# Hybrid decoder layer: the order of ScalarE's work between two head groups

### What does this kernel compute?

```python
def ssd_chunked(x, dt, a, bm, cm):
...
    xdt = x * dt[..., None]
...
    a_cum = jnp.cumsum(a_dt, axis=-1)
    decay_mat = jnp.exp(segsum(a_dt))
    cb = jnp.einsum('bclgn,bcsgn->bgcls', cm, bm)
    y_diag = jnp.einsum('bgecls,bcsgep->bclgep', cb[:, :, None] * decay_mat, xdt)
    decay_states = jnp.exp(a_cum[..., -1:] - a_cum)
    states = jnp.einsum('bclgn,bgecl,bclgep->bcgepn', bm, decay_states, xdt)
...
def ssd_mixer(z, xbc, dt_raw, conv_w, conv_b, dt_bias, a_log, d_skip, norm_w):
...
    xbc = jax.nn.silu(causal_depthwise_conv(xbc, conv_w, conv_b))
...
    y = ssd_chunked(xs, dt, a, bm, cm) + d_skip.astype(f32)[:, None] * xs.astype(f32)
    y = y.reshape(b, s, SSM_D_INNER) * jax.nn.silu(z.astype(f32))
```

### What does the change do?

ScalarE's work in the seam is put in another order. The first low mask (`am_low(0)`) moves from behind SiLU of z into the end of the loop's pass n = 6. For this the low masks get a place of their own, the space of the third and fourth raw tiles of x, which is free once these tiles are stored; the store of the third tile gets its own semaphore. The two copies of B and the second mask now come ahead of SiLU of z. The eviction of the unit u0+10 comes behind the first state copy, and the split of the weight block u0+13 that went with it comes behind the third state copy, ahead of `am_low(2)`. On SyncE's queue the load back of x (`x_back`) comes behind the loads of one more weight block.

```diff
-        xraw = sb("xraw", [P, 4, T], c=ph12)
+        raw = ExitStack()
+        xraw = sb("xraw", [P, 4, T], c=raw)
+        raw.close()
+        raw_front = sb("raw_front", [P, 2, T], c=ph12)
+        mask_low = sb("mask_low", [P, 2, T], F32R, ph12)
...
-        amask_lo = [pT[1][:, T * i:T * (i + 1)].rearrange("p (h n) -> p h n", h=4) for i in range(2)]
+        amask_lo = [mask_low[:, i, :].rearrange("p (h n) -> p h n", h=4) for i in range(2)]
...
-                                 xraw[32 * a:32 * (a + 1), q, :].rearrange("i (b n) -> i b n", n=32)).then_inc(xt_stored, 16)
+                                 xraw[32 * a:32 * (a + 1), q, :].rearrange("i (b n) -> i b n", n=32)).then_inc(xt2_stored if q == 2 else xt_stored, 16)
...
-                sp.wait_ge(xt_stored, 256 * (g + 1))
+                sp.wait_ge(xt_stored, 192 * (g + 1))
+                sp.wait_ge(xt2_stored, 64 * (g + 1))
...
                     if q == 1:
                         x_out(g, 2)
                         x_out(g, 3)
+                    if q == 2:
                         x_back(g)
...
-                def evac_gate(u, dst):
+                def evac_gate(u, dst, following=True):
...
-                    hi(u + 3)
+                    if following:
+                        hi(u + 3)
...
-                def evac_late(q):
+                def evac_late(q, following=True):
...
-                        evac_x(g + 1, q)
+                        evac_x(g + 1, q, following)
...
-                        evac_gate(u0 + OX + q, gate_tile(4 + q))
+                        evac_gate(u0 + OX + q, gate_tile(4 + q), following)
...
                     if k == 0:
                         act.wait_ge(adt_split, 1)
+                        act.wait_ge(xt2_stored, 64 * (g + 1))
+                    if k == 1:
+                        act.wait_ge(xt_stored, 192 * (g + 1))
...
                         hi(u0 + OQ + q)
+                    if n == 6:
+                        am_low(0)
                     if n < 7:
                         scale_widest(n + 1)
...
                 out_half(3)
-                act.wait_ge(g_rel, u0 + OX)
-                nc.scalar.activation(zs[:, :, :], zs[:, :, :], ACT.Silu).then_inc(z_ready, 1)
-                am_low(0)
-                evac_late(0)
-                o_out(1)
                 act.wait_ge(t_rel, tau_of(g, K_BT))
                 for q in range(2):
                     tau, par = T_(K_BT + q)
...
-                am_low(1)
-                seg_e(0)
-                if g:
-                    act.wait_ge(z_stored, 256 * g)
-                for c in range(3):
-                    if c == 1:
-                        seg_e(1)
+                def state_high(c):
                     tau, par = T_(K_ST + c)
                     t_wait(tau)
                     dst = state[:, 0, :] if c == 0 else stc[:, c - 1, :]
                     nc.scalar.activation(dst, tb[par][:, :], ACT.Copy).then_inc(t_rel, 1)
+                am_low(1)
+                act.wait_ge(g_rel, u0 + OX)
+                nc.scalar.activation(zs[:, :, :], zs[:, :, :], ACT.Silu).then_inc(z_ready, 1)
+                if g:
+                    act.wait_ge(z_stored, 256 * g)
+                state_high(0)
+                evac_late(0, False)
+                o_out(1)
+                seg_e(0)
+                state_high(1)
+                seg_e(1)
+                state_high(2)
+                hi(u0 + 13)
                 am_low(2)
                 am_low(3)
                 evac_late(1)
```

More of the change, by code:

```diff
@@ L303, in program @@
         conv_done, xc_ready, xs_ready = sem("conv_done"), sem("xc_ready"), sem("xs_ready")
-        x_turned, xt_stored = sem("x_turned"), sem("xt_stored")
+        x_turned, xt_stored, xt2_stored = sem("x_turned"), sem("xt_stored"), sem("xt2_stored")
         x_landed = [sem(f"x_landed{i}") for i in range(2)]
```

### Where does the old version spend its time?

One profiled execution on the slowest core, in us unless ns is written; L12 is line 12 of the kernel. 1 busy time (PEld: TensorE's weight loads), 2 busy tenths in 40 slices (PEclk: granted clock), 3 DMA queues, 4 the chain that ended last, 5 costly groups with the idle time before them and its releaser, 6 DMA issues.

```text
span 1222.2 us, 16210 instructions
## 1 busy us (share of the span) xinstructions
PE 1206.3 (99%) x5941; PEld 1005.7 (82%) x5941; DVE 852.0 (70%) x1573; ACT 641.4 (52%) x1193; POOL 87.1 (7%) x78
## 2 busy tenths in 40 slices
PE   7999999999999999999999999999999999999998
PEld 6998887888878887888788888888888888888887
DVE  6526898899899988999783533334788888884321
ACT  5615788678786879687866532224423323232210
POOL 1000001400051002400120000000000000000000
PEclk9999999999999999999999999999999999999999
DMA  7712243235412542144319333343233332334240
GB/s 209 199 35 70 70 104 86 52 90 107 107 44 71 112 105 61 52 103 104 104 36 317 113 104 104 104 141 121 66 104 94 96 104 86 104 96 135 98 137 35
DMA packets 230148, 124.65 MB, mean 102 GB/s; under 512 B 85197, under 2 KB 209717, under 8 KB 230069
## 3 DMA queue, kind: packets, MB, share of 16 engines
q1 hardware_dynamic: 228167, 120.40, 35.2%
q10 hardware_dynamic: 1902, 3.21, 0.7%
HBM read 110.99 MB, written 12.58 MB: 101 GB/s over the span
## 4 chain that ended last, share of the span: by engine, by line
PE 92%; ACT 3%; DVE 3%; DMA 1%; issue 1%; SPq 0%; ACTq 0%; DVEq 0%
PE g L682 16%; PE g L684 16%; PE g L683 16%; PE g L745 4%; PE g L747 4%; PE g L746 4%; PE t L675 4%; PE s L882 3%; PE ob L898 3%; PE s L1045 2%; PE s L1043 2%; PE s L1044 2%; PE t L804 1%; PE t L1045 1%; PE g L1044 1%; PE g L1045 1%
## 5 line engine op out<-in xcount | busy, mean ns | idle before, releaser
L1116 ACT ACTIVATE w_high<-wraw 128x1024 fp32r<-128x1024 f32 x175 | 184.5, 1059 | 286.7 <-DMA wraw<-in_ffn_w_up 135.8
L1667 DVE TENSOR_TENSOR w_low<-wraw,w_high 128x1024 fp32r<-128x1024 f32 x174 | 218.3, 1257 | 121.6 <-ACT w_high L1116 119.0
L682 PE MATMUL g<-hT_hi,w_high 128*128 128x512 f32 x360 | 156.4, 434 | 1.1 <-DVE hT_lo L1673 1.1
L684 PE MATMUL g<-hT_hi,w_low 128*128 128x512 f32 x360 | 141.2, 392 | 0.0
L683 PE MATMUL g<-hT_lo,w_high 128*128 128x512 f32 x360 | 140.7, 391 | 0.0
L682 PE MATMUL g<-h2T_hi,w_high 128*128 128x512 f32 x352 | 137.4, 390 | 0.2
L683 PE MATMUL g<-h2T_lo,w_high 128*128 128x512 f32 x352 | 137.0, 389 | 0.0
L684 PE MATMUL g<-h2T_hi,w_low 128*128 128x512 f32 x352 | 137.0, 389 | 0.0
L745 PE MATMUL g<-w_high,hT_hi 128*128 128x512 f32 x224 | 95.2, 425 | 0.0
L747 PE MATMUL g<-w_high,hT_lo 128*128 128x512 f32 x224 | 88.3, 394 | 0.0
L746 PE MATMUL g<-w_low,hT_hi 128*128 128x512 f32 x224 | 87.8, 392 | 0.0
(11 more groups left out here) (354 smaller groups left out, 2514.8 us busy)
## 6 DMA issues: line engine op xcount, KB each, us to landing
wraw<-in_w_in SPq DMA_DIRECT2D x140, 256.0 KB, 3.1
wraw<-in_ffn_w_up SPq DMA_DIRECT2D x88, 256.0 KB, 3.2
wraw<-in_ffn_w_down SPq DMA_DIRECT2D x44, 256.0 KB, 3.0
wraw<-in_w_proj_b SPq DMA_DIRECT2D x32, 256.0 KB, 3.2
yT_lo<-spill SPq DMA_DIRECT2D x6, 1024.0 KB, 9.9
spill<-xraw SPq DMA_DIRECT2D x64, 64.0 KB, 2.6
xcx<-spill SPq DMA_DIRECT2D x8, 512.0 KB, 4.2
wraw<-in_w_proj_a SPq DMA_DIRECT2D x16, 256.0 KB, 3.3
```

The source lines that it names most:

```text
L682: nc.tensor.matmul(gb[par][:, :], w, hi, start=k == 0, stop=False)
L684: return nc.tensor.matmul(gb[par][:, :], wl, hi, start=False, stop=last)
L1116: nc.scalar.activation(whi[slot_of(u)][:, :, :], wraw[u % 2][:, :, :], ACT.Copy).then_inc(w_hi, 1)
L1667: V.tensor_tensor(wlo[slot_of(u)][:, :, :], wraw[u % 2][:, :, :], whi[slot_of(u)][:, :, :].bitcast(F32), ALU.subtract).then_inc(w_lo, 1)
```

### How long did it take before?

| | |
|---|---|
| time, median of 3 runs | 1223.42 us |
| profiled execution: its time, its span | 1223.88 us, 1222.2 us |
| TensorE (PE) busy | 1206.3 us, 99% |
| VectorE (DVE) busy | 852.0 us, 70% |
| ScalarE (ACT) busy | 641.4 us, 52% |
| GpSimd (POOL) busy | 87.1 us, 7% |
| chain that ended last | PE 92%, ACT 3%, DVE 3%, DMA 1%, issue 1% |

### Did it help?

The edit hardly moved the run time (+0.17%).

| | before | after |
|---|---|---|
| time, median of 22 runs each | 1223.49 us | 1225.58 us (1225.28 to 1227.27) |
| ratio to the kernel before | | 1.0017, 95% interval 1.0010 to 1.0023 |
| span of the profiled execution | 1222.2 us | 1224.1 us |
| TensorE busy | 1206.3 us | 1205.5 us |

What follows compares the result with a forecast made beforehand. TensorE, busy 99% of the span, was taken to bound the kernel. Over four seams, 0.7 us added wait less 0.45 us gain gave 4 x (0.7 - 0.45) = +1.0 us, so 1224.4 us; range 1221.6 to 1226.8.

Steps and rivals of the forecast that it cites:

- The wait that was to be added: Third segment product of each seam: TensorE waits about 0.7 us for the third mask, behind the moved 1.04 us split.
- The gain set against it: First states product of each seam: TensorE gains about 0.45 us, not 1.5, since VectorE's first scaled x is also needed.
- ScalarE's holds: In the four seams, TensorE's waits for the first low mask, 4.0 us, and the copies of B, 1.9 us.
- GpSimd's slowing of the first one: First scaled x on VectorE: GpSimd, released by the earlier first segment product, may slow it; no size given.
- way to slower: Slowed VectorE products leave no gain; later exponentials delay the fifth masked product, +0.8 us a seam, 1226.6 us; slower 0.23.
- the likeliest case: Whole kernel: no change within 0.2%, 1224.4 us, chance 0.60.
- the forecast of +1.0: Sum over the four seams, 4 x (0.7 - 0.45) = +1.0 us.
- the second seam might win more: Second seam, where the wait was longest: more may be won; no size given.

### Why the prediction came out as it did

The prediction was 1224.4 us, no change within 0.2%, with the time leaning to slower; measured were 1225.58 us, 1.0017 times the kernel before. The wait that was to be added, behind the third state copy, is the main cause and was foreseen. The gain set against it came out near its forecast by luck, and two parts were not in the sum.

**Main cause.** The split of a weight block, 1.05 us on ScalarE, was moved to a place where TensorE waits for what comes behind it: between the third state copy, which itself waits for TensorE, and the third low mask. That costs 3.28 us at the third segment products of the four seams and 0.69 us at the fifth masked products. With that split alone moved into ScalarE's wait for the first states product, the kernel takes 1221.46 us instead of 1225.58, and it is faster than before (0.9977).

**The gain that did not come.** The prediction said that taking away ScalarE's holds, 5.9 us of TensorE's waits, would win little, since the first states product needs VectorE's first scaled x as well. That it waits there is shown: 4.65 us were won at the first segment product and 2.55 us lost again at the states product just behind it. But the size, 0.45 us a seam, rested on a misread row. Three VectorE products in 3.60 us were taken for 1.20 us each, so the first seemed ready near 208.4 us. In fact the first took 0.69 us and was ready at 207.89; the other two, begun while GpSimd was at work, took 1.5 us each. GpSimd's slowing of the first one was named in the prediction only as something that might come on top. It did come: GpSimd, released by the earlier segment product, made that product 1.30 us long, ready at 208.47, near where the misreading had put it. With GpSimd held back until it was made, the first states product of the first seam came about 0.9 us earlier than before the change, and the kernel took 1223.08 us instead of 1225.58. A right reading without the slowing would have made the sum 4 x (0.7 - 0.9) = -0.8 us, a forecast of faster. So GpSimd's overlap is the second cause, 2.5 us; without it and without the split in the third mask's way the kernel takes 1218.82 us (0.9954). Against the 0.45 us a seam that were forecast, 0.35, 1.01, 0.26 and 0.48 us were measured.

**The term that was too small.** For the third mask 0.7 us a seam were predicted, and 0.80 to 0.85 us measured. TensorE's recorded idle time there is 0.65 us, but before the change the product started 0.19 us ahead of the modelled end of the one before it (216.97 against 217.16), since products overlap, and a wait takes that away as well.

**The term left out of the sum.** The later split also makes the later exponentials late, and with them VectorE's chain of masked products. The prediction had this only in its way to slower. It happened in the likeliest case too, about 0.21 us in three seams and 0.05 us in the fourth. VectorE had no room there before: in the first seam the operand was made at 228.80 us and the product began at 228.95, and after the change 229.54 and 229.69, the same 0.15 us apart. Four times 0.12 us at the mask and 0.69 us here, less the 0.3 us by which the gain was larger than predicted, make 0.9 of the 1.1 us that the change cost beyond the forecast of +1.0; the rest is not placed.

**The part that was not priced.** The change also lets x be loaded back behind one more weight block. The prediction only said that the second seam might win more. In fact the parts of the change stand so: the first mask in the last attention unit alone gives 1.0000 of the time before; with the order of loads as well 0.9980 (1221.62 us); with the new order on ScalarE as well, which is the whole change, 1.0017. With the order of loads alone undone the changed kernel takes 1229.17 us. With the old order of loads a weight block comes 0.65 to 0.70 us late in the second seam, in the kernel before as well, and with the loads alone undone 0.49 us in the third too. With the first mask moved, ScalarE's SiLU and VectorE's products then follow late, GpSimd slows one VectorE product more, and TensorE waits up to 2.8 us ahead of one states product. So the second seam won more than the others, 1.01 us, only because the order of loads was changed with the rest.

**The copies of B ahead of SiLU of z** are worth nothing measurable: with the old order, but the mask and the loads as in the change, TensorE waits 4.7 us ahead of the states products, with the new one 4.8 us. With the first mask gone from ahead of them, the copies come in time at their old place; what the product then waits for is VectorE.

The Trainium skill bears on the slow VectorE product: the page "SBUF — State Buffer", section "Who interferes with whom", states that a VectorE instruction with two inputs in SBUF contends with a GpSimd instruction that reads SBUF, that the ports they share are an exclusive lock, and that the order of issue decides which of the two blocks. The trace agrees within 0.15 us: GpSimd's product ran from 206.74 to 207.93, VectorE's started at 207.17 and ended at 208.47, where waiting for GpSimd's end and then 0.69 us would have ended at 208.62.

### To carry to other kernels

When an engine's queue is put in another order, price each instruction where it lands and not only where it leaves: behind a copy that waits for TensorE and ahead of something TensorE waits for, 1 us costs 0.8 us each time, while 1.6 us of the same engine's wait a little earlier would have taken it for nothing. Ahead of a wait that is to be removed, look for the second releaser of the next product (here VectorE, ready 1.1 us after TensorE came), and for what the earlier release sets going on a neighbour that slows it. Read the products of a merged row one by one before dividing its time among them: here 3.60 us were 0.69, 1.55 and 1.52 us, not three times 1.20. An order of loads that makes one block some tenths of a microsecond late can cost almost as much as the order of the instructions: 3.6 us here, against 4.1 us for the split.

### What did the runs show of the hardware?

Which of the two engines began first decided what a VectorE product of 128x512 float32 cost. Begun ahead of GpSimd's product it took 0.68 to 0.69 us, even where GpSimd began only 0.02 us later (the kernel before, fourth seam, at 602.30 us). Begun while GpSimd's product was running it took 1.30 to 1.55 us and ended about 0.55 us after that product's end, in all four seams before and after.

With the order of loads alone undone, after a wait of 2.77 us TensorE's granted clock stood at 0.50, the lower level of 1.2 GHz, in the windows from 343 to 346 us, while TensorE was busy without a break, and product starts lay 0.43 us apart instead of 0.23; this cost 1.58 us on top of the wait. In the same execution a wait of 2.61 us in the third seam was followed by a full clock. So was a wait of 2.76 us in the profiled execution of the kernel with the first mask alone, while six of that kernel's ten runs, the slower ones, had a mean clock under 1.000. So a wait of this length is sometimes followed by the lower clock. That such waits are what spread that kernel's times, 1221.97 to 1226.57 us, is likely but not shown; the kernel before, whose longest wait in the seams was 1.5 us, had runs at 0.997 to 0.999 as well. The Trainium skill, page "TensorE: Matmul & The Clock Gate", section "What's actually happening", states that the clock has just two levels, 1.2 and 2.4 GHz; the 0.50 in the windows agrees.
